# Dense products on weighted raw x, with 1/rms applied when VectorE takes them; decay on ScalarE; packed parameters

## The diff under test

The dense products of the first projection take x times the norm's weight, without 1/rms. The host lays x out in channels, so it comes in four quarters and nothing is turned on TensorE; ScalarE and VectorE make the high and the low part of the weighted x directly. The squares of x are summed while the first tiles run: ScalarE squares, VectorE adds, a product with ones adds over the partitions, ScalarE takes the root, VectorE the reciprocal `rb`. VectorE then takes each finished product of this projection out of PSUM, times `rb`, where ScalarE took it before. In the recurrent stage these are the convolution input and the gelu branch (ScalarE's gelu then reads what VectorE wrote), in the gated stages the gate's product, in attention q, k and v. The first four tiles have a PSUM bank each. The decay `aa = 2 * rc - 1` moves from VectorE to ScalarE. All parameters come in one packed load, the gate weights and the router weights in one load each instead of several, and the last states are stored in one store, without a turn on TensorE.

```diff
+        def x_tile(k):
+            return x0[:, k // QK, T * (k % QK):T * (k % QK + 1)]
+
+        lru_banks = [bank[0], bank[1], bank[6], bank[7]]
...
-            for f in range(2):
-                sp.dma_start(x0[:, f, :], xp[:, f, :]).then_inc(x_in[f], 16)
-            sp.dma_start(x0[0:TAIL, 2, :], xp_tail).then_inc(x_in[2], 16)
-            sp.dma_start(x0[TAIL:TB, 2, :], x_sample[0]).then_inc(x_in[2], 16)
-            sp.dma_start(tile_of(0)[:, 0:D // 2], w_in_v[:, COL["xb"], 0:D // 2])\
-              .then_inc(par_in, 16)
...
-                sp.dma_start(dst, src).then_inc(par_in, 16)
-            sp.dma_start(tile_of(0)[:, D // 2:], w_in_v[:, COL["xb"], D // 2:])\
-              .then_inc(ring_in[0], 16)
+            def x_quarter(q):
+                sp.dma_start(x0[:, q, :], x_channels[:, QK * T * q:QK * T * (q + 1)]).then_inc(x_in[q], 16)
+
+            x_quarter(0)
+            sp.dma_start(tile_of(0)[:, 0:D // 2], w_in_v[:, COL["xb"], 0:D // 2]).then_inc(half_in, 16)
+            x_quarter(1)
+            x_quarter(2)
+            sp.dma_start(tile_of(0)[:, D // 2:], w_in_v[:, COL["xb"], D // 2:]).then_inc(ring_in[0], 16)
+            x_quarter(3)
 
             def load(tile, slot, src):
...
+            def upper_x(q):
+
+                for k in range(QK * q, QK * (q + 1)):
+                    a.activation(hH[:, k, :], x_tile(k), ACT.Copy, scale=gain_col(k)).then_inc(hH_ready, 1)
+
+            a.dma_start(prm_all[:, :], params).then_inc(par_in, 16)
...
-            for k in range(KT):
-                if k == 5:
-                    a.wait_ge(ring_in[0], 16)
-                    split(0, 0, 1, (1,))
-                a.wait_ge(h_ps, k + 1)
-                a.activation(hH[:, k, :], bank[4 + k % 4][:, 0:T], ACT.Copy,
-                             scale=prm[:, C_N1 + k:C_N1 + k + 1]).then_inc(hH_ready, 1)
+            for q in (1, 2):
+                a.wait_ge(x_in[q], 16)
+                upper_x(q)
+            a.wait_ge(ring_in[0], 16)
+            split(0, 0, 1, (1,))
+            a.wait_ge(x_in[3], 16)
+            upper_x(3)
             split(1, 1, 1)
+            for q in range(QUARTERS):
+                a.activation(sqx[:, q, :], x0[:, q, :], ACT.Square).then_inc(square_ready, 1)
             own.link(a.activation(lz[:, 0, :], prm2[:, C_LAM:C_LAM + KT], ACT.Abs))
             a.activation(lz[:, 1, :], lz[:, 0, :], ACT.Exp, scale=-1.0).then_inc(par_ready, 1)
+            ahead(T_LRU, 4, 0, 0)
+            a.wait_ge(sumsq_ps, 1)
+            a.activation(root[:, :], tr[0][:, 0:T], ACT.Sqrt, bias=eps_p[:, :], scale=1.0 / D)\
+             .then_inc(rms_ready, 1)
...
             def lru(i):
                 for b in range(2):
                     n = 2 * i + b
-                    tile = T_LRU + 2 * n
-                    ahead(T_LRU, 4, i, 2 * b)
-                    a.wait_ge(half_done, 2 * (tile + 1))
-                    need(a, xc_ready, n)
-                    need(a, tails_ready, 2 * n)
-                    a.activation(xpad[:, HIST:HIST + TP], acc[0][:, 0:TP], ACT.Copy).then_inc(xb_ready, 1)
-                    a.activation(xpad[:, XW - TS:XW], acc[0][:, TP:T], ACT.Copy).then_inc(xb_ready, 1)
-                    a.wait_ge(xb_ready, 2 * n + 2)
-                    a.sem_inc(acc_used[0], 1)
-                    prev = not (isinstance(n, int) and n == 0)
+                    first = isinstance(n, int)
+                    if not (first and n == 0):
+                        ahead(T_LRU, 4, i, 2 * b)
+                    prev = not (first and n == 0)
+                    if first:
+                        ahead(T_LRU, 4, i, 2 * b + 1)
                     if prev:
-                        if isinstance(n, int) and n == 1:
+                        if first:
                             a.wait_ge(negh_ready, 1)
                         gate_values(n - 1)
-                    ahead(T_LRU, 4, i, 2 * b + 1)
+                    if not first:
+                        ahead(T_LRU, 4, i, 2 * b + 1)
                     if prev:
                         upper(n - 1)
-                    a.wait_ge(half_done, 2 * (tile + 2))
-                    a.activation(gy[:, :], acc[1][:, 0:T], ACT.Gelu_apprx_tanh).then_inc(gy_ready, 1)
-                    a.wait_ge(gy_ready, n + 1)
-                    a.sem_inc(acc_used[1], 1)
+                    a.wait_ge(yraw_ready, n + 1)
+                    a.activation(gy[:, :], gy[:, :], ACT.Gelu_apprx_tanh).then_inc(gy_ready, 1)
 
...
-                a.wait_ge(th_ready, 2 * n + 1)
+                a.wait_ge(th_ready, 3 * n + 1)
                 a.activation(sq[:, :], th[:, :], ACT.Sqrt).then_inc(th_ready, 1)
+                a.wait_ge(lru_s, LRU_STEPS * n + 2)
+                a.activation(aa[:, :], rc[:, :], ACT.Identity, bias=minus1[:, :], scale=2.0).then_inc(th_ready, 1)
...
-                a.wait_ge(half_done, 2 * (base + 2 * m + 1))
+                a.wait_ge(graw_ready, m + m0 + 1)
                 need(a, mix_ready, m + m0)
-                a.activation(sg[:, :], acc[0][:, 0:T], ACT.Sigmoid).then_inc(sg_ready, 1)
-                a.wait_ge(sg_ready, m + m0 + 1)
-                a.sem_inc(acc_used[0], 1)
+                a.activation(sg[:, :], graw[:, :], ACT.Sigmoid).then_inc(sg_ready, 1)
...
-                a.activation(dst[:, j % 2, :], acc[(3 * j + c) % 2][:, 0:T], ACT.Copy).then_inc(qkv_ready, 1)
-                a.wait_ge(qkv_ready, 3 * head + c + 1)
-                a.sem_inc(acc_used[(3 * j + c) % 2], 1)
+            a.wait_ge(ob_ready, KT)
+            a.dma_start(last_states, states[:, :]).then_inc(st_out, 16)
...
-            def first_turn(k):
-
-                need(pe, h_ready, k - 3)
-                turn(bank[4 + k % 4], xn0, k).then_inc(h_ps, 1)
...
+            pe.wait_ge(consts, NCONST)
+            ones_warm(WARM)
...
+            def sum_squares():
+
+                pe.wait_ge(sumsq_s, 1)
+                for c in range(2):
+                    ins = pe.matmul(tr[0][:, 0:T], ones32[:, :], sqx[:, 0, c * T:(c + 1) * T],
+                                    start=(c == 0), stop=(c == 1))
+                ins.then_inc(sumsq_ps, 1)
+
             def lru(i):
                 for b in range(2):
                     n = 2 * i + b
+                    first = isinstance(n, int)
                     for c in range(2):
                         tile_product(T_LRU + 4 * i + 2 * b + c, 2 * b + c, T_LRU // 2 + 2 * i + b, hH, hL,
-                                     first=isinstance(n, int) and n == 0 and c == 0)
-                        if c == 0 and not (isinstance(n, int) and n == 0):
+                                     first=first and n == 0 and c == 0,
+                                     between=[(SUMSQ_AT, sum_squares)] if first and 2 * b + c == 2 else (),
+                                     into=lru_banks[2 * b + c] if first else None)
+                        if c == 0 and not first:
                             gate_products(n - 1, 1 - b, i + b)
+                if isinstance(i, int):
+                    gate_products(0, 0, 1)
 
...
-            norm(1, xn_ready, False, xn0, x0)
-
-
+            def lower_x(q):
+
+                for k in range(QK * q, QK * (q + 1)):
+                    v.wait_ge(hH_ready, k + 1)
+                    v.scalar_tensor_tensor(hL[:, k, :], x_tile(k), gain_col(k), hH[:, k, :].bitcast(F32),
+                                           ALU.mult, ALU.subtract).then_inc(h_ready, 1)
+
+            v.wait_ge(par_in, 16)
+            lower_x(0)
             split(0, 0, (0,))
+            lower_x(1)
+            lower_x(2)
+            split(0, 0, (1,))
+            lower_x(3)
+            split(1, 1)
+
+            ahead(T_LRU, 4, 0, 0)
+            v.wait_ge(square_ready, QUARTERS)
+            own.step(v.tensor_tensor(sqx[:, 0, :], sqx[:, 0, :], sqx[:, 1, :], ALU.add))
+            own.link(v.tensor_tensor(sqx[:, 2, :], sqx[:, 2, :], sqx[:, 3, :], ALU.add))
+            own.link(v.tensor_tensor(sqx[:, 0, :], sqx[:, 0, :], sqx[:, 2, :], ALU.add))
+            v.tensor_tensor(sqx[:, 0, 0:2 * T], sqx[:, 0, 0:2 * T], sqx[:, 0, 2 * T:4 * T], ALU.add)\
+             .then_inc(sumsq_s, 1)
...
-            for k in range(KT):
-                if k == 5:
-                    split(0, 0, (1,))
-                v.wait_ge(hH_ready, k + 1)
-                v.scalar_tensor_tensor(hL[:, k, :], bank[4 + k % 4][:, 0:T], prm[:, C_N1 + k:C_N1 + k + 1],
-                                       hH[:, k, :].bitcast(F32), ALU.mult, ALU.subtract).then_inc(h_ready, 1)
...
-            LRU_STEPS = 12
+            v.wait_ge(rms_ready, 1)
+            own.link(v.reciprocal(rb[:, :], root[:, :]))
...
                     need(v, xc_ready, n)
                     v.tensor_copy(cw[:, b, :], taps3[:, :, ds(n, 1)]).then_inc(cw_ready, 1)
                     v.tensor_copy(xpad[:, HIST + TP:HIST + TP + HIST], hist3[:, :, ds(n, 1)]).then_inc(cw_ready, 1)
-                    ahead(T_LRU, 4, i, 2 * b)
-
+                    first = isinstance(n, int)
```

(217 more changed lines are left out.)

70 lines of the change are left out of this document (19 added, 51 removed).

## What the kernel has to compute

```python
h = rmsnorm(x, norm1_g)                       # x * rsqrt(mean(x*x) + eps) * g
q, k, v, xb, yg, ga, gb = split(h @ w_in)     # 7 x 2048 columns
o_a = stick_breaking_attention(q, k, v, cache)
xc  = causal_conv(xb, conv_prev, conv_w, conv_b)
r, i = sigmoid(xc @ wa + ba), sigmoid(xc @ wx + bx)
log_a = 8 * r * log_sigmoid(lam)
h_t = exp(log_a) * h_{t-1} + sqrt(-expm1(2 * log_a)) * (i * xc)     # RG-LRU, a scan over the frames
o_b = gelu(yg) * h_t
mixed = sigmoid(ga) * (o_a @ w_pa) + sigmoid(gb) * (o_b @ w_pb)
x1 = x + mixed @ w_o
y = rmsnorm(x1 + hmoe(rmsnorm(x1, norm2_g)), final_norm_g)          # 16 experts, 4 groups
```

## Baseline

| | |
|---|---|
| time, median of 3 | 1634.83 us (1634.68 to 1636.87) |
| profiled execution | 1636.59 us, span 1634.8 us |
| mean granted TensorE clock | 0.997 |
| busy: TensorE / VectorE / ScalarE / GpSimd | 1580.9 / 707.7 / 627.6 / 136.5 us |
| share of the chain that ended last | TensorE 73%, DMA 11%, ScalarE 5%, issue 5%, VectorE 4% |

### One profiled run, no edit

One profiled execution on the slowest core, in us unless ns is written; L12 is line 12 of the kernel. 1 busy time (PEld: TensorE's weight loads), 2 busy tenths in 40 slices (PEclk: granted clock), 3 DMA queues, 4 the chain that ended last, 5 costly groups with the idle time before them and its releaser, 6 DMA issues.

```text
span 1634.8 us, 27768 instructions
## 1 busy us (share of the span) xinstructions
PE 1580.9 (97%) x10825; PEld 1279.1 (78%) x10825; DVE 707.7 (43%) x1120; ACT 627.6 (38%) x1062; POOL 136.5 (8%) x184
## 2 busy tenths in 40 slices
PE   7999999999999999999999999999999999999896
PEld 7999999999999999999999999999533334323221
DVE  5888897434444544454444444654311110110111
ACT  6666665333334444444443333544211211201212
POOL 1644451000000000000000000000000000000000
PEclk9999999999999999999999999999999999999999
DMA  7344444443454455445453447686899999999996
GB/s 222 137 154 155 157 162 171 180 165 154 181 204 143 163 195 183 148 156 193 93 212 154 162 183 207 254 315 227 336 417 394 421 421 420 421 420 421 421 421 244
DMA packets 95097, 400.04 MB, mean 245 GB/s; under 512 B 25920, under 2 KB 45232, under 8 KB 49936
## 3 DMA queue, kind: packets, MB, share of 16 engines
q1 hardware_dynamic: 85312, 385.41, 61.9%
q0 software_dynamic: 2096, 8.85, 1.4%
q10 hardware_dynamic: 7616, 4.79, 0.9%
HBM read 389.51 MB, written 10.29 MB: 245 GB/s over the span
## 4 chain that ended last, share of the span: by engine, by line
PE 73%; DMA 11%; ACT 5%; issue 5%; DVE 4%; POOL 1%; SPq 0%; ACTq 0%; DVEq 0%; POOLq 0%
PE bank L1217 15%; PE bank L1219 15%; PE bank L1218 15%; PE bank L1430 13%; DMA raw<-in_expert_w_down 5%; DMA raw<-in_expert_w_up 5%; PE bank L1456 2%; PE bank L1392 2%; PE bank L1390 2%; PE bank L1391 2%; ACT wH L768 1%; ACT L834 1%; PE bank L1321 1%; DVE rc L1734 1%; DVE hs L1746 1%
## 5 line engine op out<-in xcount | busy, mean ns | idle before, releaser
L1217 PE MATMUL bank<-hH,wH 128*128 128x288 f32 x1792 | 538.0, 300 | 6.0 <-ACTq L836 2.7
L1219 PE MATMUL bank<-hH,wL 128*128 128x288 f32 x1792 | 531.3, 296 | 0.0
L1659 DVE TENSOR_TENSOR wL<-ring,wH 128x1024 fp32r<-128x1024 f32 x320 | 388.0, 1230 | 329.4 <-ACT wH L768 321.5
L1218 PE MATMUL bank<-hL,wH 128*128 128x288 f32 x1792 | 523.3, 292 | 0.0
L768 ACT ACTIVATE wH<-ring 128x1024 fp32r<-128x1024 f32 x319 | 334.3, 1057 | 475.5 <-PE bank L1219 433.8
L1217 PEld LDWEIGHTS bank<-hH,wH 128*128 128x128 f32 x1792 | 337.0, 188 | 12.8 <-issue 6.9
L1218 PEld LDWEIGHTS bank<-hL,wH 128*128 128x128 f32 x1792 | 341.6, 191 | 0.3
L1219 PEld LDWEIGHTS bank<-hH,wL 128*128 128x128 f32 x1792 | 336.1, 188 | 0.0
L1430 PE MATMUL bank<-raw,hgs 128*64 128x512 f32 x1024 | 244.5, 602 | 18.2 <-DMA raw<-in_expert_w_up 12.3
L1430 PEld LDWEIGHTS bank<-raw,hgs 128*64 128x64 f32 x1024 | 65.7, 136 | 154.9 <-issue 101.4
L1217 PE MATMUL bank<-oH,wH 128*128 128x288 f32 x512 | 151.9, 297 | 0.5 <-DVE oL L1758 0.5
(11 more groups left out here) (308 smaller groups left out, 1456.6 us busy)
## 6 DMA issues: line engine op xcount, KB each, us to landing
raw<-in_expert_w_up SPq DMA_DIRECT2D x128, 1024.0 KB, 26.7
ring<-in_w_in SPq DMA_DIRECT2D x111, 1024.0 KB, 5.1
raw<-in_expert_w_down SPq DMA_DIRECT2D x64, 1024.0 KB, 27.3
ring<-in_w_pb SPq DMA_DIRECT2D x16, 1024.0 KB, 6.8
ring<-in_w_pa SPq DMA_DIRECT2D x16, 1024.0 KB, 6.8
ring<-in_w_o SPq DMA_DIRECT2D x16, 1024.0 KB, 5.1
kcT<-in_cache_k SPq DMA_DIRECT2D x16, 256.0 KB, 2.7
cV<-in_cache_v SPq DMA_DIRECT2D x16, 256.0 KB, 3.0
```

The costliest lines, as they stand in the source:

```text
L1217: pe.matmul(dst, hi, rH[:, k, :], start=(k == 0), stop=False)
L1218: pe.matmul(dst, hi, rL[:, k, :], start=False, stop=False)
L1219: ins = pe.matmul(dst, lo, rH[:, k, :], start=False, stop=(k == KT - 1))
L1659: v.tensor_tensor(lo[:, :, :], ring[slot][:, 8 * half:8 * half + 8, :], hi[:, :, :].bitcast(F32), ALU.subtract).then_inc(lo_ready, 1)
```

## Expected

The prediction took a VectorE-ScalarE loop to pace the recurrent stage: 11 us lost there, plus 5 at the start, minus 1 given back, makes 15 us slower, so 1649 us, range 1627 to 1663.

## On the chip

Change in run time: +0.63%.

The changed kernel takes 1646.51 us (median of 4, 1644.45 to 1647.29) against 1635.39 us before: ratio 1.0063, 95% interval 1.0051 to 1.0075. It is slower by 0.6%. The profiled execution of after took 1646.1 us and its span is 1644.4 us, 9.6 more than the span of before.

A forecast was written before the change was run, and what follows sets the result against it.

The forecast's parts named there:

- a loop between VectorE and ScalarE, not TensorE, paces the stage: Recurrent stage before the change: the two engines feed each other with a period of 14.14 us per channel.
- The forecast of the loop: Recurrent stage after the change: 14.9 us per channel, 0.8 more than before.
- The stretch from the recurrence's end to the next recurrence: Recurrent stage: low parts, take, gelu, high parts, low parts, convolution take and tail copies reach 8.6 us, against 7.15 before.
- The loss: Recurrent stage: 0.8 us more per channel over 14 channels, about 11 us.
- VectorE's two takes and the gelu's wait for one of them lengthen the loop: Recurrent stage: VectorE gets both takes; gelu waits for one behind two low parts, starting at about 3.2 us.
- The decay (2 * rc - 1, moved to ScalarE): VectorE's recurrence: losing this operation saves 0.7 us, from 6.99 to 6.3 us.
- the early start is not kept: Start: first dense product some 10 us earlier, but the squares' chain makes the first recurrence some 5 us later.
- the dropped turn of the states: TensorE no longer turns the states, which gives back about 1 us.
- The way to the other side: Rival: takes fill VectorE's waits, loop about 13.7 us, early start kept, kernel about 1624 us; chance of faster 0.17.
- The sum of 15 us: Whole kernel: 11 us from the loop plus 5 at the start minus 1 given back, slower.

## Looking back

### Why the prediction was right, and where its terms were off

The main cause of the outcome is the order of VectorE's queue in the recurrent stage. VectorE's take of the gelu branch's product out of PSUM stands behind two low parts of a weight tile (2.36 us), ScalarE's gelu waits for that take (1.07 us idle in each period), and the high parts that VectorE needs next stand behind gelu. The loop between the two engines went from 14.19 to 14.72 us per channel, 6.7 us from the first channel to the last. With the same work and the take ahead of the low parts the loop took 13.55 us and the kernel 1629.63 us, against 1646.51 changed and 1635.4 to 1636.1 before.

- That a loop between VectorE and ScalarE, not TensorE, paces the stage: right. TensorE's work in the loop is the same in the kernel with the take behind and in the one with the take ahead of the low parts, and the period moved by 1.17 us. In the changed kernel neither VectorE nor ScalarE waited for TensorE between 100 and 260 us, while TensorE waited for VectorE.
- The forecast of the loop, 14.9 us per channel: 14.72 was measured. The stretch from the recurrence's end to the next recurrence was put at 8.6 us and took 8.33; the recurrence was put at 6.3 and took 6.42. The loss was put at 11 us over 14 channels; it was 6.7, mainly since 14.72 and not 14.9 stands against 14.19 and not 14.14.
- That VectorE's two takes and the gelu's wait for one of them lengthen the loop: right together, but the takes alone would not have done it. From the end of one recurrence to the next VectorE waited 1.28 us before and 1.29 in the changed kernel, so the takes came on top. With the take ahead of the low parts it waits 0.45 us, and the same two takes fit into a loop that is shorter than before. With both takes back on ScalarE (and 1/rms left out there) the loop took 14.07 us and the kernel 1637.4.
- The decay (2 * rc - 1, moved to ScalarE), put at 0.7 us: mis-sized. With it put back on VectorE the period rose by 0.13 us and the kernel took 1648.01 us. That the recurrence's forecast of 6.3 us lies so near the measured 6.42 is therefore luck: it did become 0.57 us shorter, but mostly since its first operation takes 0.33 us to the next start instead of 0.67, which was not forecast. Why that operation is shorter stays open.
- That the early start is not kept: right, but the size was off. The first dense product came at 10.20 us instead of 21.31, and the first recurrence 0.6 us later than before, where 5 us were forecast. Without the squares, their additions, root and reciprocal (1/rms left at 1) it began 10.3 us earlier and the kernel took 1636.16 us; so this chain ate the whole gain of the start, but hardly more.
- The passages between stages were not in the sum, but for 1 us that the dropped turn of the states on TensorE was to give back. In the profiles the way from the last recurrence to attention took 222.0 us before and after: TensorE's wait of 1.2 us for the turned states is gone, and one of 1.9 us has come, for the first gate's product, whose take now stands on VectorE behind the last recurrence. The way from attention's first score product to the experts took 1.6 us more and the experts 0.7. Neither was tried alone, so their causes stay open.
- The way to the other side, that the takes fill VectorE's waits, with a loop at TensorE's pace of 13.7 us, the early start kept and 1624 us: the order of the takes decides it. With the take ahead the loop reached 13.55 us, so TensorE's pace is at most that and not 13.7. The kernel reached 1629.63 us, since the early start was still lost.

The forecast of 1649 us lies 2.5 us above the measured time. The sum of 15 us stands against 11.1 between the medians and 9.6 between the two profiled executions. In the latter the loop's loss and the start's were both put too high (by 4.3 and 4.4 us), while 2.3 us from attention on were left out and the 1 us to be given back does not show in the net. So the mechanism of the loop was right, and part of the nearness of the number is errors that cancel.

The busy time of TensorE's products hides all this: over the whole span it is 1580.9 us before and 1579.6 after. From 60 to 260 us, the recurrent stage (which in the kernel with the take ahead ends at about 258), the views of before, of after, and of the kernel with the take ahead read (busy us of TensorE's products and its weight loads first, then VectorE, ScalarE, GpSimd, each with its count):

```profile
60.00:260.00 200.00, 196.85 (x1420) 190.21 (x1419) 178.43 (x310) 136.85 (x199) 97.12 (x112) 1.00 0.42 156
```

```profile
60.00:260.00 200.00, 189.90 (x1358) 182.86 (x1357) 173.93 (x324) 132.86 (x180) 86.68 (x109) 0.99 0.41 155
```

```profile
60.00:260.00 200.00, 198.42 (x1451) 194.72 (x1450) 183.73 (x349) 144.02 (x196) 89.42 (x112) 1.00 0.44 165
```

The counts tell most: 1420, 1358 and 1451 products in the same 200 us. The Trainium skill, "Perfetto Trace Analysis", section "Identifying the Most-Contended Engine", says that the busy share of matmuls is no good measure of how near the peak a kernel is, because they are pipelined, and names the busy share of weight loads among what to use instead. This case agrees: before, the products fill 98.4% of the stretch and the weight loads 95.1%; with the take ahead, 99.2% and 97.4%. The number of products rises by 2.2%, the time of the weight loads by 2.4%, and that of the products by only 0.8%.

### What to carry to other kernels

Moving an operation from one engine to another moves its place in a queue as well: look at what stands ahead of it there, and at who waits for its result. Where two engines feed each other in a loop, put the operation that the other engine waits for first, ahead of work that is only done in advance: here that order was worth 16.9 us with the same work. An early start is worth what the first consumer of its result makes of it, so follow the chain to the first value that needs everything.

### What the runs showed of the hardware

ScalarE's table load, which brings in the table of the function that follows, doesn't wait here for that function's input: in the changed kernel it ran from 116.90 to 118.18 us, while gelu's input came only at 119.23. It took 1.28 us, and in the kernel with the take ahead, where the input was ready, gelu started 0.01 us behind it (114.62 and 114.63). The Trainium skill, "ScalarE: Activation LUTs", section "What ACT_TABLE_LOAD costs", states 1283 ns for the load, as the trace has it, and a further drain of about 1380 ns for each switch. The second part does not show here, neither between the load and gelu nor ahead of the load, which starts 0.02 us after `oH` ends (113.32 and 113.34); for this kernel the measured 1.28 us count.

An operation taken out of a chain on VectorE need not give back the time of its row: in the loop the decay lasts 0.66 us, and its removal gave 0.13 us per period. Nor does the same operation always take the same time: in the last channel, where GpSimd has no work, the decay lasts 0.31 us and the product behind it 0.45, and without the decay that product lasts 0.46. In the loop, while GpSimd computes a convolution, it lasts 0.81 without the decay. Whether GpSimd is the reason was not tried.

TensorE's clock fell in the changed kernel after TensorE had waited for the squares. The views by stage of after (the third number from the end is the granted clock, as a share of 2.4 GHz):

```profile
26.00:31.00 5.00, 1.15 (x9) 0.91 (x7) 4.93 (x5) 0.23 (x1) 0.00 (x0) 1.00 0.01 3
31.00:33.00 2.00, 1.84 (x5) 1.32 (x6) 1.73 (x11) 0.00 (x0) 0.00 (x0) 0.62 0.00 0
33.00:36.00 3.00, 3.00 (x18) 3.00 (x17) 2.76 (x9) 2.77 (x4) 0.00 (x0) 0.69 0.02 5
```

TensorE is busy for 1.15 of 5 us, the granted clock is then 0.62 and 0.69 of 2.4 GHz on average, a mix of its two levels (1.2 and 2.4 GHz), and 1.00 again from 36 to 44 us. It fell twice more, at waits of TensorE of 1.87 and 2.03 us: to 0.76 between 50 and 54 us and to 0.66 between 75 and 80. From 80 to 260 us, the rest of the recurrent stage, it is 1.00. After the first fall the products start 0.24 us apart (33.21, 33.45, 33.69), at 1.00 about 0.13. That is an estimated 0.8 us for the seven starts from 33.21 to 34.65, at a place where TensorE waits for the other engines again soon after (0.56 us at 45.67). The interval of the loop that holds the last fall is 14.67 us, as long as the others.
